# Attention bias stored with the group innermost, and cache copies placed between the weight loads of a two-layer decoder step

**Profile.** The page is one execution under the profiler, slowest core; times in us unless marked ns, Lnnn a source line. Parts: engine busy times, 40 slices in busy tenths (PEclk is TensorE's granted clock), DMA queues, the critical chain, the costliest instruction groups (busy, mean ns, idle before and its releaser), DMA issues.

```text
span 1272.0 us, 16186 instructions
## 1 busy us (share of the span) xinstructions
PE 1142.9 (90%) x5441; PEld 736.3 (58%) x5442; DVE 428.3 (34%) x843; ACT 224.4 (18%) x508; POOL 225.1 (18%) x484
## 2 busy tenths in 40 slices
PE   5999799999949899974999999999474999999998
PEld 2887688778822688863455455554353455545554
DVE  3356456755820466123111011112733111101113
ACT  1122122122110144111111111111001111111110
POOL 1014212411410122002022222210002022222210
PEclk9999899999957699975899999999665899999999
DMA  9999999999789988899999999999999699999996
GB/s 372 332 380 379 397 387 359 342 398 386 273 291 357 395 263 292 333 364 322 329 431 429 428 398 405 417 392 389 377 335 332 263 390 392 388 390 392 399 423 229
DMA packets 62931, 462.64 MB, mean 364 GB/s; under 512 B 12112, under 2 KB 20192, under 8 KB 47888
## 3 DMA queue, kind: packets, MB, share of 16 engines
q1 hardware_dynamic: 49136, 440.29, 89.5%
q0 software_dynamic: 5536, 18.88, 4.0%
q10 hardware_dynamic: 8232, 3.13, 1.0%
HBM read 455.19 MB, written 183.41 MB: 502 GB/s over the span
## 4 chain that ended last, share of the span: by engine, by line
PE 59%; DVE 7%; issue 3%; DMA 3%; ACT 1%; POOL 1%; ACTq 1%; POOLq 0%; DVEq 0%; SPq 0%
PE bank L1228 17%; PE bank L1214 11%; PE bank L1254 8%; PE bank L1203 5%; PE bank L1165 2%; PE bank L1097 2%; DMA region_a<-in_w_up_dram 2%; PE bank L1124 1%; PE bank L1132 1%; PE bank L1144 1%; PE bank L1175 1%; PE bank L285 1%; PE bank L1260 1%; PE bank L1104 1%; PE bank L1121 1%
## 5 line engine op out<-in xcount | busy, mean ns | idle before, releaser
L1053 PE MATMUL bank<-uT,ring_lo 128*128 128x264 f32 x1152 | 273.9, 392 | 8.5 <-DVE uT L298 6.0
L1053 PEld LDWEIGHTS bank<-uT,ring_lo 128*128 128x128 f32 x1152 | 218.0, 194 | 48.8 <-issue 9.7
L1214 PE MATMUL bank<-scratch 128*128 128x128 f32 (+1 forms) x768 | 149.3, 328 | 18.0 <-POOL scratch L568 18.0
L1214 PEld LDWEIGHTS bank<-scratch 128*128 128x128 f32 (+1 forms) x768 | 113.9, 204 | 50.6 <-POOL scratch L568 18.2
L783 DVE RECIPROCAL scratch<-scratch 128x264 f32<-128x264 f32 x48 | 86.5, 1802 | 112.0 <-ACT scratch L630 112.0
L1228 PE MATMUL bank<-ring_lo,scratch 128*64 128x512 f32 x512 | 117.5, 613 | 0.0
L1254 PE MATMUL bank<-ring_lo,scratch 128*64 128x512 f32 x512 | 113.4, 595 | 0.8 <-issue 0.8
L1228 PE MATMUL bank<-region_a,scratch 128*64 128x512 f32 x512 | 112.6, 592 | 0.9 <-DMA region_a<-in_w_up_dram 0.9
L959 DVE TENSOR_TENSOR scratch<-bank,scratch 128x512 f32<-128x512 f32 x16 | 11.1, 692 | 291.6 <-PE bank L1228 291.6
L553 POOL TENSOR_TENSOR small<-epsc 128x1 f32<-128x1 f32 x83 | 16.0, 195 | 387.4 <-PE bank L1260 334.8
L1228 PEld LDWEIGHTS bank<-region_a,scratch 128*64 128x64 f32 x512 | 37.0, 137 | 73.9 <-issue 73.9
(11 more groups left out here) (220 smaller groups left out, 1206.4 us busy)
## 6 DMA issues: line engine op xcount, KB each, us to landing
out_dram<-in_cache_kv_w_dram SPq DMA_DIRECT2D x128, 1023.5 KB, 18.0
ring_lo<-in_w_gate_dram SPq DMA_DIRECT2D x32, 2048.0 KB, 12.0
region_a<-in_w_up_dram SPq DMA_DIRECT2D x32, 2048.0 KB, 15.2
ring_lo<-in_w_down_dram SPq DMA_DIRECT2D x32, 2048.0 KB, 16.1
ring_lo<-in_w_qkv_dram SPq DMA_DIRECT2D x18, 2048.0 KB, 17.0
out_dram<-in_cache_kv_w_dram SPq DMA_DIRECT2D x32, 1022.0 KB, 33.2
ring_lo<-in_cache_kv_w_dram POOLq DMA_DIRECT2D x24, 512.0 KB, 10.4
ring_lo<-in_cache_kv_w_dram SPq DMA_DIRECT2D x6, 2048.0 KB, 13.8
```

Source lines behind the costliest of these rows:

```text
L1053: last = mm(z_bank[s % 4][:, 0:T], w[:, k, at:at + P], uT[:, k, :], start=(k == 0), stop=(k == KT - 1))
L1214: last = mm(bank[m // 4][:, m % 4 * P:(m % 4 + 1) * P], u_tok[0:sizes[b], b, m * P:(m + 1) * P], pick[0:sizes[b], b, :], start=(b == 0), s ...
```

**Old kernel.**

| what | value |
|---|---|
| median of 3 runs | 1272.0 us (1271.73 to 1274.61) |
| the profiled execution: its time, its span | 1273.8 us, 1272.0 us |
| mean granted TensorE clock | 0.915 |
| busy share: TensorE, VectorE, ScalarE, GpSimd | 90%, 34%, 18%, 18% |
| chain that ended last, by engine | PE 59%, DVE 7%, issue 3%, DMA 3% |
| queue that holds loads and copies (q1) | 440.29 MB, 89.5% of 16 engines |
| median us from issue to landing: copy piece (x128), gate load, up load, down load | 18.0, 12.0, 15.2, 16.1 |

**Task.**

```python
def dilated_band(q, k, v, window, dilation, bias_tab):     # for each of 3 groups (window, dilation)
    ...
    bias = bias_tab.astype(jnp.float32)[t5_bucket(jnp.maximum(step, 0) * dilation)]
    sc = jnp.einsum('brnqhe,brnkhe->brnhqk', qs, ks, preferred_element_type=jnp.float32) * (HEAD_DIM ** -0.5)
    sc = sc + jnp.transpose(bias, (2, 0, 1))
    p, den, lse = softmax_parts(sc, valid[:, None])
...
new_kv.append(jnp.stack([k_ext[:, -buf_len:], v_ext[:, -buf_len:]], axis=2))   # caches of the samples
...
hp = moe_ffn(hp, ffn_norm[i], router_group_w[i], router_group_b[i], router_expert_w[i],
             router_expert_b[i], w_gate[i], w_up[i], w_down[i])
```

**Patch.** The bias table in DRAM becomes head, distance, group. The window of a row is then one contiguous run of 256 x 3 values (3 KB) where it was three runs of 1 KB, and VectorE reads the bias of one group with a step of three elements; the copy that builds the table writes with the same step. The cache copies are dealt out otherwise: two behind the second gate load and two behind the first up load ahead of layer 0's experts, and three behind the second up load; eight behind each of the first two down loads; one more in each of the first four pairs of both expert loops; and 30 copies spread over the last `next_pair` of layer 0, of which 14 stand between or ahead of weight loads and 16 behind. The number of copies and their sizes stay.

```diff
--- before.py
+++ after.py
@@ -80,7 +80,7 @@
 
 
     qkvs_dram = nc.dram_tensor("qkv_of_samples", [NS, 3, G, D], F32, kind="Internal").ap()
-    bias_dram = nc.dram_tensor("bias_by_distance", [H, G, BV], F32, kind="Internal").ap()
+    bias_dram = nc.dram_tensor("bias_by_distance", [H, BV, G], F32, kind="Internal").ap()
 
     with ExitStack() as ctx:
         def sb(name, shape):
@@ -145,7 +145,7 @@
         x_tok = cut(0, (3, D))
         sq = cut(4352, (KT, T))
         bucket_p = cut(6528, (G, BV))
-        bias_rows = cut(7680, (G, BV))
+        bias_rows = cut(7680, (BV, G))
 
         zn = cut(0, (4, T))
         zsq = cut(4 * T, (2, T))
@@ -171,7 +171,8 @@
         v_st = cut(0, (2, 2, G * P))
         probs = cut(1536, (2, 9 * P))
         probsT = cut(3840, (2, 9 * P))
-        bias_t = ring_lo[:, 3 * SLOT:3 * SLOT + 4 * G * SEQ].rearrange("p (n g k) -> p n g k", n=4, g=G)
+        bias_win = ring_lo[:, 3 * SLOT:3 * SLOT + 4 * G * SEQ].rearrange("p (n x) -> p n x", n=4)
+        bias_t = ring_lo[:, 3 * SLOT:3 * SLOT + 4 * G * SEQ].rearrange("p (n k g) -> p n g k", n=4, g=G)
 
         u_tok = cut(0, (3, D))
 
@@ -362,8 +363,8 @@
 
             def bias_load(h, b):
 
-                sp.dma_start(bias_t[:, b], bass.AP(tensor=bias_dram.tensor, offset=h * (G * BV),
-                                                   ap=[[1, P], [BV, G], [1, SEQ]])).then_inc(bias_landed[b], 16)
+                sp.dma_start(bias_win[:, b], bass.AP(tensor=bias_dram.tensor, offset=h * (G * BV),
+                                                     ap=[[G, P], [1, SEQ * G]])).then_inc(bias_landed[b], 16)
 
             for half in range(2):
                 for g in range(G):
@@ -407,49 +408,51 @@
                 move(2, 6, n)
             sp.wait_ge(biased, H)
             expert(1, 1, 0)
+            move(1, 1, 0)
+            move(1, 1, 1)
             sp.wait_ge(qk_staged, PAIRS)
             sp.wait_ge(v_staged, PAIRS)
             expert(0, 0, 1)
+            move(1, 1, 2)
+            move(1, 1, 3)
             expert(1, 1, 1)
-            for n in range(PIECES[1]):
-                move(1, 1, n)
-            sp.wait_ge(wo_ready, KT)
-            expert(0, 0, 2)
-            expert(1, 1, 2)
             for n in range(10, 13):
                 move(2, 0, n)
-            for b in range(2, 7):
-                for n in range(PIECES[1]):
-                    move(1, b, n)
+            sp.wait_ge(wo_ready, KT)
+            for odd, b in ((0, 2), (1, 4)):
+                expert(odd, odd, 2)
+                for n in range(2 * PIECES[1]):
+                    move(1, b + n // PIECES[1], n % PIECES[1])
 
             def next_pair(r, rounds, moves):
 
-                sp.wait_ge(gate_done, rounds)
-                for odd in range(2):
-                    expert(r * 2 + odd, odd, 0)
-                sp.wait_ge(up_done, rounds)
-                for odd in range(2):
-                    expert(r * 2 + odd, odd, 1)
-                for move_args in moves:
-                    move(*move_args)
-                sp.wait_ge(y_half, rounds * 2)
-                for odd in range(2):
-                    expert(r * 2 + odd, odd, 2)
+                moves = moves + ((),) * (6 - len(moves))
+                for what in range(3):
+                    if what == 2:
+                        sp.wait_ge(y_half, rounds * 2)
+                    else:
+                        sp.wait_ge((gate_done, up_done)[what], rounds)
+                    for odd in range(2):
+                        expert(r * 2 + odd, odd, what)
+                        for move_args in moves[2 * what + odd]:
+                            move(*move_args)
 
             def rounds_at(layer, p):
                 return sp.value_load(rounds_i[0:1, ds(p + layer * (NP + 1), 1)], min_val=1, max_val=MAX_ROUNDS)
 
             sp.wait_ge(rounds_ready, 1)
-            with sp.Fori(1, NP + 1) as p:
-                next_pair(p, rounds_at(0, p), [(2, 7, p - 1)])
-            for b in range(1, 6):
-                for n in range(IN_QKV, 16):
-                    move(2, b, n)
+            with sp.Fori(1, NP // 2 + 1) as p:
+                next_pair(p, rounds_at(0, p), ((), (), (), ((2, 7, p - 1),), (), ((1, 6, p - 1),)))
+            with sp.Fori(NP // 2 + 1, NP) as p:
+                next_pair(p, rounds_at(0, p), ((), (), (), ((2, 7, p - 1),), (), ()))
+            late = [(2, b, n) for b in range(1, 6) for n in range(IN_QKV, 16)]
+            next_pair(NP, rounds_at(0, NP), (late[0:2], late[2:4], late[4:7], late[7:10], late[10:14], late[14:]))
             sp.wait_ge(rounds_ready, 2)
-            with sp.Fori(1, NP) as p:
-                next_pair(p + NP, rounds_at(1, p), [(2, 7, p + 7)])
-            for n in range(PIECES[1]):
-                move(1, 7, n)
+            with sp.Fori(1, NP // 2 + 1) as p:
+                next_pair(p + NP, rounds_at(1, p), ((), (), (), ((2, 7, p + 7),), (), ((1, 7, p - 1),)))
+            with sp.Fori(NP // 2 + 1, NP) as p:
+                next_pair(p + NP, rounds_at(1, p), ((), (), (), ((2, 7, p + 7),), (), ()))
+            move(2, 7, 7)
             move(2, 0, 15)
             move(2, 7, 15)
 
@@ -607,7 +610,7 @@
             ac.wait_ge(setup_done, 1)
             norm_root(ac, 0, h_filled, KT)
             ac.wait_ge(bias_copied, 1)
-            dma(bias_dram.rearrange("h g d -> h g d"), bias_rows[0:H, :, :]).then_inc(bias_stored, 16)
+            dma(bias_dram.rearrange("h d g -> h (d g)"), bias_rows[0:H, :, :].rearrange("h d g -> h (d g)")).then_inc(bias_stored, 16)
             dma(bucket_s[:], c_bucket_sample.rearrange("g n k -> n g k")).then_inc(consts_landed, 16)
             dma(same_batch[:], c_same_batch).then_inc(consts_landed, 16)
             dma(rank[:], c_rank[:, 0:NE]).then_inc(consts_landed, 16)
@@ -764,7 +767,7 @@
             dve.wait_ge(vecs_copied, 1)
             dve.wait_ge(bias_made, 1)
             for g in range(G):
-                last = vec.tensor_copy(bias_rows[0:H, g, :], bank[4 + g][0:H, 0:BV])
+                last = vec.tensor_copy(bias_rows[0:H, :, g], bank[4 + g][0:H, 0:BV])
             last.then_inc(bias_copied, 1)
             for g in range(G):
                 chain(vec.tensor_copy(tabrep[:, g, :, :], tab[0:NB, g * H:(g + 1) * H].rearrange("p (a h) -> p a h", a=1).to_broadcast([NB, NS, H])))
@@ -842,8 +845,9 @@
                     vec.tensor_tensor_reduce(out=probs[:, b, 0:G * P].rearrange("p (g k) -> p g k", g=G), in0=bank[0][:, 0:G * P].rearrange("p (g k) -> p g k", g=G),
                                              in1=bias_t[:, s, :, P:], scale=1.0, scalar=NEG, op0=ALU.add, op1=ALU.max,
                                              accum_out=small[:, 16 + c:17 + c])
-                    vec.tensor_tensor_reduce(out=probs[:, b, 3 * P:7 * P], in0=bank[1][:, :], in1=bias_t[:, s, 0:2, :].rearrange("p g k -> p (g k)"),
-                                             scale=1.0, scalar=NEG, op0=ALU.add, op1=ALU.max, accum_out=small[:, 17 + c:18 + c])
+                    vec.tensor_tensor_reduce(out=probs[:, b, 3 * P:7 * P].rearrange("p (g k) -> p g k", g=2),
+                                             in0=bank[1].rearrange("p (g k) -> p g k", g=2), in1=bias_t[:, s, 0:2, :], scale=1.0,
+                                             scalar=NEG, op0=ALU.add, op1=ALU.max, accum_out=small[:, 17 + c:18 + c])
                     chain(vec.tensor_tensor_reduce(out=probs[:, b, 7 * P:], in0=bank[2][:, 0:SEQ], in1=bias_t[:, s, 2, :],
                                                    scale=1.0, scalar=NEG, op0=ALU.add, op1=ALU.max, accum_out=small[:, 18 + c:19 + c]))
                     vec.tensor_scalar(small[:, c + 3:c + 4], small[:, 16 + c:17 + c], -1.0, None, ALU.mult)
```

**Outcome.**

| kernel | median | runs |
|---|---|---|
| before | 1273.1 us | 1271.73 to 1274.61 (4) |
| after | 1332.09 us | 1328.03 to 1335.31 (4) |

A forecast was written before the change was run, and what follows sets the result against it. TensorE was taken to set the pace, with the DMA queue nearly full but in time. 1272.0 - 0.9 (wait for up weights) + 0.1 (stepped bias read) = 1271.2 us; forecast 1271 us, range 1266.5 to 1275.5.

The forecast's parts named there:

- The step that failed: TensorE's list: the wait for weights occurs nowhere else, so the other re-dealt copies have nothing to give back; no time counted.
- The strongest way to a slower kernel: Attention: stepped SBUF read doubles a head's three adds, 1.66 us, for 16 heads; about 1298 us; chance of slower 0.13.
- The wait that was to go: Layer 0's second expert pair: up weights, 0.9 us late behind 23 copies, come in time behind 16; minus 0.9 us.
- Two copies a pair: First four pairs of an expert loop: 12.6 MB weights plus 2.1 MB copies in 34.63 us, 424 GB/s, just fits.
- The stepped bias read: Attention: VectorE reads the bias with a step, judged by the copy at L887, 692 against 683 ns; plus 0.1 us.

**Why the prediction was wrong.**

The kernel became 59 us slower, 1332.09 against 1273.1 us, where no difference was forecast (1271 us, 1266.5 to 1275.5).

**The main cause.** ScalarE issues seven loads for the later pooling layer just ahead of the norm that opens layer 0's experts. The change put seven copies of 1 MB instead of four into the DMA queue while ScalarE was issuing the router's weights. One of those issues then took 24.06 us instead of 17.10, and ScalarE came to its pooling loads at 549.25 us instead of 541.64, behind the moment (549.00) at which SyncE starts its long run of copies. (The attention ended later too, but that moved ScalarE's first issue and SyncE's run alike, by 1.2 us.) The first of the loads, 1 MB in 1 KB pieces, went into ScalarE's queue in 0.39 us; the six small ones behind it then took 52.5 us to issue, and the norm's first step started at 602.26 us instead of 548.29. No engine computed anything from 550 to 602 us. With three copies alone moved forward in the old kernel it took 1353.6 us (1.0635); with the three moved back in the new one 1276.77 us (1.0019); with every copy left and only the 1 MB load issued last of the seven, 1279.6 us (1.0071). Those three runs show the cause from both sides: where the copies stand makes ScalarE late, and the 1 MB load ahead of the small ones turns being late into a wait. The issue of the router's weights took 16.5 to 17.1 us with four copies ahead of it and 23.9 to 27.2 us with seven; how the copies lengthen it was not measured.

**The step that failed.** The prediction argued that, as TensorE's list had one wait for weights, the other re-dealt copies had nothing to give back, and it put what they could cost at nothing. It looked at who waits for data of the moved queue. It didn't look at who else issues DMAs in that stretch and what stands behind those issues in its program. The trace before had the warning: a 17.10 us issue of a small router load on ScalarE just behind seven transfers issued by SyncE (three loads of 2 MB and four copies), and the last issue over only 2.4 us before a run of 23 copies. Waits in issuing are not in TensorE's list, and in busy shares they count as nothing (ScalarE was 18% busy). The strongest way to a slower kernel that it named, a stepped read that doubles VectorE's adds (about 1298 us), was another one. What the runs showed in its place is a 52.5 us wait in issuing on ScalarE, which made TensorE wait 55.3 us.

The Trainium skill, "DMA: Bandwidth & Descriptors", section "Issuing engines are not separate DMA queues", says that DMAs of several engines end up on the same 16 DMA engines and interleave. This agrees with the traces, where ScalarE's 1 MB load lands 5.4 us after its issue before and 63.3 us after. It calls the sequencer's time to start a DMA usually small relative to the DMA itself; in the changed kernel it was 0.39 us for the 1 MB load and 24.06 us for a router load of 16 KB.

**The wait that was to go.** The prediction took off 0.9 us for TensorE's wait for the up weights of the second pair of experts, as 16 copies stand ahead of them instead of 23. The wait is gone, and the stretch from the first to the third pair's gather fell from 80.45 to 78.53 us. But the changed kernel doesn't test the step: the long wait ahead of the experts let the DMA queue run empty (0 GB/s from 631 to 664 us) before these weights were issued at 681.94 us. In the kernels without the long wait the stretch took 78.31 us with 16 copies ahead (pooling loads on SyncE), 78.45 with 19 (three copies moved back) and 78.81 with all 23 (the bias layout alone), and none of them lists the wait. So it went with the layout alone too, and that the fewer copies removed it isn't shown. The stretch lost more than 0.9 us in part because TensorE stood still a second time in the old kernel, for 0.77 us ahead of the down products.

**Two copies a pair.** The prediction held that two copies beside the weights of one pair, 424 GB/s, just fit. That was right: the pairs with two copies take 34.63 us, as before, and the slices of both loops show 422 and 419 to 429 GB/s.

**The stepped bias read.** The prediction put it at 0.1 us, from a copy that steps through PSUM (the memory that TensorE writes); the bias lies in another memory, SBUF. The adds went from 686, 554 and 419 ns to 844, 683 and 498, 366 ns a head or 5.9 us in 16 heads, of which about 2.7 came on the path by the stretch of the attention in the kernel with the layout alone (105.2 against 102.5 us). With the layout alone the kernel took 1276.51 against 1274.06 us (1.0016, interval 1.0003 to 1.0028). The term was mis-sized, from a row on the other memory. The Trainium skill, "SBUF — State Buffer", section "Door 1: The DMA port swizzle", states that float32 can be stepped by up to four elements for free, as lines are 16 bytes, and also that a line wants at least two accesses for full bandwidth; by my arithmetic a step of three gives most lines only one. This case measures 23% more for the 512 element add, and the measurement decides.

**A smaller loss that wasn't thought of.** The norm's sums on TensorE took 6.27 us instead of 3.84, at a granted clock of 0.61 instead of 1.00. While TensorE had nothing to do, the granted clock had fallen to 0.50, half speed (1.2 GHz), from 560 to 604 us. The wait can't be the whole reason: the same sums took 5.27 us (0.72) with the bias layout alone and 5.53 us (0.69) with the three copies moved back, both without the wait, and 5.23 us (0.73) in the old kernel with the three copies moved forward, behind a wait of 80.4 us. What lowers the clock there stays open.

**What to carry to other kernels.**

Before transfers are moved in one queue, list every issue of every other engine in the same stretch, its duration and what that engine does next; an issue of tens of microseconds on a compute engine is a wait. Loads that are needed much later should not be issued by a compute engine just ahead of critical work, least of all small ones behind a large one of many small pieces. Issue them from an engine that has nothing urgent there (SyncE was held 49.3 us by them, and three of ten runs still took 1298 to 1328 us), or put the large one last (here 1332.09 to 1279.6 us by the order of seven loads). A gap of 2.4 us between the last issue and a burst of copies, as the profile before shows it, is no margin: with ScalarE 7.6 us later at its pooling loads the kernel lost 59 us.

**What the runs showed of the hardware.**

In these runs an issue was cheap (0.4 to 0.7 us) unless it followed many unserved pieces in its own queue, on either engine: behind the 1 MB load of 1 KB pieces the next small loads took 52.5 us on ScalarE and 49.3 us for four of them on SyncE. SyncE's copies of 1 MB were issued back to back, 23 of them in 14.4 us, at 1 MB each faster than they can be served (the page before shows at most 431 GB/s). How many pieces a queue takes before an issue waits was not measured. The wait went with the length of SyncE's run of copies (37.7 us from the start of a run with 8 copies, 53.3 us with 16, 78.3 us with 20 in the kernel with the old bias layout), though not in proportion. A step of three elements in an SBUF operand made VectorE's add of 512 float32 elements 844 instead of 686 ns, and that of 256 elements 498 instead of 419.
